# Moving one small mask tile ahead of the weight buffers in the order of SBUF allocation

## The edit

The line that allocates `mask_r` moves from behind `tables_sb` to ahead of `w_high`. The tile is 264 float32 wide, so it takes 1056 bytes of each partition. `w_high`, `w_low`, `w_raw`, `mod_x`, `squares_sb` and `tables_sb` therefore start 1056 bytes later, and `mask_r` starts where `w_high` did. Tiles ahead of them and behind `mask_r`'s old place keep their addresses. By the sizes of the tiles, `w_high` started at byte 107648 of the partition, a multiple of 64; it now starts at 108704, which is 32 past a multiple of 64, and so do the other five. No instruction, wait, size or order of work is changed.

```diff
         KH, KL = (sb(n, [P, 4, S + L], F32R) for n in ("k_high", "k_low"))
         QM = sb("q_masked", [P, 4, 2, S], F32R)
+        MASKR = sb("mask_r", [P, 2 * P + HEADS], F32R)
         WH, WL = (sb(n, [P, ROOM, 512], F32R) for n in ("w_high", "w_low"))
         RAW = sb("w_raw", [P, 2, 4, 512])
         MX = sb("mod_x", [P, NK, 32])
         SQC = sb("squares_sb", [P, len(SQ), P])
         TAB = sb("tables_sb", [P, 2, S])
-        MASKR = sb("mask_r", [P, 2 * P + HEADS], F32R)
         COLS = sb("cols_sb", [P, N_COLS])
```

## What the kernel has to compute

```python
h = rmsnorm(x, g_pre[i])
proj = h @ w_in[i]                       # 1024 wide input, all in float32
...
y_a = (att_a * silu(gate_a)) @ w_branch_a[i]
y_b = (att_b * silu(gate_b)) @ w_branch_b[i]
m_a, m_b = split(sigmoid(h @ w_merge[i]), 2)
out = (m_a * y_a + m_b * y_b) @ w_out[i]
x = x + rmsnorm(out, g_post[i])
e = p[i] @ w_ple[i]
x = x + rmsnorm(sigmoid(x @ w_ple_gate[i]) * e, g_ple[i])
...
# second block, per layer: modulation from c, projection, mixer, w_out[layer]
```

## Baseline

| | |
|---|---|
| median of 3 runs | 1344.95 us (1344.6 to 1345.9) |
| the profiled execution's own time | 1345.9 us |
| span of the profiled execution | 1344.0 us |
| TensorE matmul busy | 1266.0 us, 94% of the span |
| VectorE, ScalarE, GpSimd busy | 680.5, 624.0, 459.4 us |
| mean granted TensorE clock | 0.981 of full speed |
| chain that ended last, by engine | PE 71%, DVE 11%, ACT 7%, issue 3%, DMA 3%, POOL 3% |

### Profiler output for the unedited kernel

How to read it: one execution, slowest core, us unless ns; L and a number is a source line. 1 busy time by engine, 2 the same in 40 slices (tenths; PEclk the granted TensorE clock), 3 DMA queues, 4 the chain that set the end, 5 groups by cost and what they waited for, 6 DMA issues and landing times.

```text
span 1344.0 us, 19533 instructions
## 1 busy us (share of the span) xinstructions
PE 1266.0 (94%) x7148; PEld 1001.9 (75%) x7148; DVE 680.5 (51%) x1287; ACT 624.0 (46%) x1336; POOL 459.4 (34%) x360
## 2 busy tenths in 40 slices
PE   7999999999999979869999999999988999999998
PEld 6877776776788767668887788787766878677776
DVE  4666965655315143184837757724704701565353
ACT  6544326654533244262356666626325422655533
POOL 5533433321344343361233333322342033221342
PEclk9999999999999999879999999999999999999999
DMA  6422541110442733350232220011063132121442
GB/s 224 132 71 66 186 157 63 48 45 30 141 140 86 267 138 127 126 191 13 76 125 82 89 103 32 33 63 64 32 221 125 64 137 80 63 95 63 156 131 89
DMA packets 28429, 140.33 MB, mean 104 GB/s; under 512 B 4304, under 2 KB 5712, under 8 KB 15728
## 3 DMA queue, kind: packets, MB, share of 16 engines
q1 hardware_dynamic: 21584, 117.72, 25.0%
q10 hardware_dynamic: 6752, 21.35, 4.7%
HBM read 122.74 MB, written 6.29 MB: 96 GB/s over the span
## 4 chain that ended last, share of the span: by engine, by line
PE 71%; DVE 11%; ACT 7%; issue 3%; DMA 3%; POOL 3%; ACTq 0%; DVEq 0%; SPq 0%; POOLq 0%
PE psum L642 46%; PE psum L670 5%; DMA w_raw<-stream 3%; PE psum L774 2%; POOL w_low L1181 2%; DVE arena L2202 2%; PE psum L998 2%; PE psum L865 2%; ACT w_high L1357 2%; PE psum L1166 2%; DVE small L2199 2%; PE psum L630 1%; PE psum L982 1%; PE psum L851 1%; DVE arena L2020 1%
## 5 line engine op out<-in xcount | busy, mean ns | idle before, releaser
L1181 POOL TENSOR_TENSOR w_low<-w_raw,w_high 128x512 fp32r<-128x512 f32 x264 | 353.8, 1354 | 711.7 <-ACT w_high L1357 711.4
L1357 ACT CAST w_high<-w_raw 128x512 fp32r<-128x512 f32 x264 | 158.0, 622 | 329.4 <-PE psum L642 170.6
L642 PE MATMUL psum<-x_high,w_high 128*128 128x512 f32 x528 | 223.1, 423 | 6.6 <-POOL w_low L1181 2.4
L642 PE MATMUL psum<-x_low,w_high 128*128 128x512 f32 x528 | 208.4, 395 | 0.0
L642 PE MATMUL psum<-x_high,w_low 128*128 128x512 f32 x528 | 208.3, 394 | 0.0
L642 PEld LDWEIGHTS psum<-x_high,w_high 128*128 128x128 f32 x528 | 100.1, 190 | 50.3 <-issue 24.5
L642 PE MATMUL psum<-w_high,x_high 128*128 128x512 f32 x288 | 117.7, 409 | 15.8 <-ACT w_high L1357 10.1
L642 PEld LDWEIGHTS psum<-x_high,w_low 128*128 128x128 f32 x528 | 100.3, 190 | 22.4
L642 PE MATMUL psum<-w_low,x_high 128*128 128x512 f32 x288 | 114.6, 398 | 0.0
L642 PE MATMUL psum<-w_high,x_low 128*128 128x512 f32 x288 | 114.6, 398 | 0.0
L642 PEld LDWEIGHTS psum<-x_low,w_high 128*128 128x128 f32 x528 | 100.7, 191 | 16.5 <-issue 0.7
(11 more groups left out here) (454 smaller groups left out, 2681.1 us busy)
## 6 DMA issues: line engine op xcount, KB each, us to landing
w_raw<-stream SPq DMA_DIRECT2D x98, 1024.0 KB, 4.9
x_kept<-arena ACTq DMA_DIRECT2D x8, 512.0 KB, 4.6
arena<-x_kept ACTq DMA_DIRECT2D x8, 512.0 KB, 5.4
arena<-bias ACTq DMA_DIRECT2D x8, 512.0 KB, 4.0
q_masked<-e_q_high SPq DMA_DIRECT2D x24, 96.0 KB, 2.6
arena<-x SPq DMA_DIRECT2D x4, 512.0 KB, 5.2
arena<-x ACTq DMA_DIRECT2D x4, 512.0 KB, 6.0
arena<-ctx ACTq DMA_DIRECT2D x4, 512.0 KB, 5.2
```

The source lines that it names most:

```text
L642: mm = pe.matmul(o, l, r, start=(first and n == 0 and kind != "fc"), stop=(last and n == len(passes) - 1))
L1181: pool.tensor_tensor(PLACE[u][1], RAW[:, g % 2, u % 4, :], PLACE[u][0].bitcast(F32), ALU.subtract).then_inc(w_lo, 1)
L1357: act.copy(PLACE[u][0], RAW[:, g % 2, u % 4, :]).then_inc(w_hi, 1)
```

## Expected

The prediction took TensorE to bound the kernel and summed one term per kind of access: 1344.95 + 0 = about 1345 us. It forecast 1345.0 us, within 1342.0 to 1350.0 us.

## Measured

The kernel now needs 0.53% more time.

The change made the kernel slower: 1350.38 us (median of 6 runs, 1347.34 to 1351.95) against 1343.93 us for the kernel before (6 runs, 1338.04 to 1345.9), a ratio of 1.0053 with a 95% interval of 1.0034 to 1.0073. That is 6.5 us. At 1350.38 us the time lies 0.4 us above the range forecast. The profiled execution of the kernel after has a span of 1346.2 us at a mean granted clock of 0.986; the one of before has 1344.0 us at 0.981. The two spans alone therefore show little of the loss, and it has to be read from single instructions.

A forecast was written before the change was run, and what follows sets the result against it.

The forecast's parts named there:

- TensorE sets the end: Products with streamed weights alone hold 51% of the chain; transfers into w_raw 3%, w_low subtraction 2%, w_high cast 2%.
- the term of TensorE: Matmuls reading the shifted tiles: no change in duration, 389 ns for 512 columns and 378 ns for transforms, so 0 us.
- the cast, the subtraction and the transfer: Accesses around w_raw, w_high and w_low: together 7% of the chain, about 94 us; a guessed 1% change is 0.9 us.
- The way to a slower end: Transfers and subtraction pay 10% for the odd start: about 7 us more, 1352 us; slower by over 0.2%, chance 0.19.
- a cost of places against each other: Accesses colliding on equal offsets, perhaps in the w_low subtraction, are parted by the shift; faster by over 0.2%, chance 0.11.

The follow-up runs named there:

- the four slow arrangements: The kernel before with weight tiles moved by 1056 (the change), 32, 1088 or 1152 bytes: 1350.1, 1352.3, 1351.0 and, in one run, 1349.0 us.

## Afterwards

### Why the prediction was wrong

**The main cause.** In this kernel a product with streamed weights reads one operand from `w_high` or `w_low` and the other from `x_high`, `ctx_high`, `b_high` or their low parts. Before the change all of these stood at equal places modulo 256 bytes (`x_high` starts at byte 1152 of the partition and `w_high` at 107648, both 128 past a multiple of 256, and every tile between them is a multiple of 256 long), and 512-column matmuls followed each other every 227 ns. The change put the weight tiles 32 bytes (modulo 256) off the others, and the same matmuls follow each other every 234 ns (median). Over the trace this is 13.3 us of TensorE, less 0.45 us in 256-column matmuls. With the two weight tiles moved by 32 bytes and every tile behind them by 64 the kernel took 1352.3 us against 1342.1 us; with all operands moved by 32 bytes together it took 1341.8 us, and with the change padded so that the tiles move 1536 bytes, six times 256, 1342.3 us against 1343.5 us for the kernel before beside it.

**Right: nothing is added or reordered, and TensorE sets the end.** The prediction said that addresses could act only through the length of single accesses, and that products with streamed weights hold 51% of the chain that ended last. The instructions are the same in both kernels, and because these products hold half of that chain, a rise of 3% in their spacing was felt at the end.

**Wrong, and the step that failed: the term of TensorE was set to zero.** It rested on two readings. First, a 512-column matmul lasted 389 ns from `w_high` and also from places in `k_high` "at other offsets". Some of those places are other modulo 2048, but none is modulo 256: rows of `k_high` are 3072 bytes long and the units in it start 1024 bytes in, both multiples of 256. The comparison held constant just what the change varies. Second, two transform matmuls of 257 and 255 columns lasted 378 ns, one starting 4 bytes past the other. They did not react to the change either (378 ns after it, though their stationary tile moved by 1056 bytes), but they never stood at equal places: `arena`, which they stream, starts on a multiple of 256, and the matrix in `squares_sb` 128 past one before the change and 160 past one after it. They are also plain float32, at 378 ns for half the columns, and so matmuls of another kind. One row of the same trace did speak against zero: the one weight unit kept in `w_spare`, inside `arena`, which lies on a multiple of 256 while `x_high` lies 128 past one, ran its 512-column matmuls at 394 ns against 389, one every 232.9 ns. The term measured 12.8 us of TensorE instead of 0.

**Right: the cast, the subtraction and the transfer.** The prediction gave them no change to speak of. Medians went from 621 to 622 ns, from 1290 to 1293 ns, and stayed at 4.9 us. With `w_raw`, `mod_x`, `squares_sb` and `tables_sb` moved by 1056 bytes and the weight tiles left, the kernel took 1343.8 us, a ratio of 1.0013 (0.9994 to 1.0031). The way to a slower end that was named, a 10% price on transfers and subtraction, did not occur; the time that it gave, 1352 us, lay near the truth by accident.

**The wrong question.** The prediction asked whether a start off a multiple of 64 bytes is dear. It is not: with 32 bytes of padding that put the tiles back on a multiple of 64 the kernel was as slow, 1351.0 us, and with every operand off such a multiple it was as fast as before. What counts is the difference between the two operands. The forecast did name a cost of places against each other, but only as accesses that collide before the change and are parted by it, which would have made the kernel faster; equal places were the good ones.

**Where the 12.8 us went.** The medians differ by 6.5 us. Part of the gap is the granted clock: 21 later runs of the kernel before fall by 1.15 us for each 0.001 of mean clock, and they had a median clock of 0.983 where the runs of the change had 0.985. In the two profiled executions the granted clock stood at 1.2 GHz for 34 us after the change and for 48 us before it, at 2.4 GHz otherwise. Set against each other matmul by matmul, the kernel after loses 12.5 us in the close distances at the full clock (12.8 us of it in products with `w_high` and `w_low`, the rest gives 0.3 us back), gains 8.0 us where one of the two executions was at 1.2 GHz, and gains 2.2 us in the longer distances, in which TensorE waits or changes products: its last matmul starts 2.2 us later. At equal clock the change costs about 10.7 us. For the four slow arrangements the sums of the longer spacing were 12.8, 13.0, 7.9 and 11.0 us and the losses at equal clock 10.7, 10.7, 5.9 and 9.8 us: most of the longer spacing reaches the end. The rest, 1.2 to 2.3 us, is about what the traces show of shorter waits (2.2, 2.6, 2.6 and 3.1 us). Whether the slower pitch itself earns a higher clock was not settled: the slow arrangements had medians of 0.985, 0.983, 0.980 and 0.985, the kernel before 0.983 and 0.981.

**What stays open.** Why the difference matters is not shown. The loading of stationary operands overlaps the matmuls (in a stretch of 200 us of the kernel before, loads were busy for 147 us and matmuls for 192 us), and an unequal place may make the two reads meet; this is only argued. At the granted clock of 1.2 GHz the spacing was 427 ns with equal and with unequal places. The Trainium skill, page "SBUF — State Buffer", section "SBUF: two separate sides", says that "PE, ACT, and DVE's dedicated pair never wait on anyone". The traces show no other engine in this cost either, but they do show TensorE slowed by the places of its own two operands, 234 ns against 227. The page "TensorE: Matmul & The Clock Gate" of the Trainium skill, section "Back-to-back issue gap", says that in a stream the spacing is set by the weight load and the matmul together. The traces fit that in so far as the spacing went from 227 to 234 ns with the places of the loaded and the streamed operand against each other, while the loads' own median stayed at 188 ns. The place of the moving operand less that of the stationary one was tried, modulo 256 bytes, at 0, 32, 64, 128, 192 and 224, and at 96 in 12 matmuls only; 160, and any under 32, were not tried.

### What to carry to other kernels

When an edit moves tiles, compare the places of the two operands of the busiest matmuls modulo 256 bytes, not each one's alignment, and look at the distance from one matmul to the next: 7 ns in 227 is hardly seen in busy shares (TensorE 94% before, 95% after) but was worth 0.5 to 0.9% here. A small tile of odd size (1056 bytes) belongs behind the operands of TensorE or needs padding to a multiple of 256; padded to 1536 bytes it cost nothing. Before using rows as evidence that a place does not matter, check that they differ in what the change alters, and look for a row that already stands where the change will put things, as the unit in `w_spare` did (394 ns against 389).

### What the runs showed of the hardware that was not expected

- 512-column matmuls on rounded float32, full clock: spacing 227 ns when the two operands start at equal places modulo 256 bytes; 232 to 234 ns (median) with the weight tile moved by 32 or 128 bytes. The sign counts: with the moving operand 64 bytes past the stationary one it was 229 to 230 ns, with it 64 bytes short of it 233 ns.
- At a granted clock of 1.2 GHz the same spacing was 427 ns at equal places (49 distances) and 427 ns at a difference of 32 bytes (21 distances).
- 256-column matmuls of the same products went the other way: median spacing 120 ns at equal places, 118 ns with the weight tile moved by 32 bytes, 115 ns by 64. They are few (about 570 distances), so it mattered little.
- 128-column matmuls of `squares_sb` with `arena`, plain float32, did not react: the most frequent spacings are 108 and 109 ns before and after. `arena` starts on a multiple of 256 and `squares_sb` 128 past one before and 160 past one after, so equal places were not among them.
- The kernel before, unchanged, varied from 1337.66 to 1348.41 us over the 34 runs beside the experiments, following the mean granted clock at about 1.2 us for each 0.001. Two executions have to be compared at like clock before a difference of half a per cent is read from them.
